# Three re-orderings in the feed-forward part of a two-layer decoder step: low parts of activation sums, low parts of the last down blocks, and normalised chunks

### What is the reference?

```python
def ffn_ple(x, p_l, l, prm):
    hn = rmsnorm(x, prm['g_ffn'][l])
    x = x + (jax.nn.silu(hn @ prm['w_ff1'][l]) * (hn @ prm['w_ff3'][l])) @ prm['w_ff2'][l]
    u = rmsnorm(x, prm['g_ple'][l])
    return x + jax.nn.sigmoid(u @ prm['w_ple_gate'][l]) * (p_l @ prm['w_ple_proj'][l])
# D_MODEL = 1024, D_FF = 2816, 520 tokens
```

### Which lines change?

The low (and high) parts of T2 and T3 are made before the gate of block 1 instead of after its hidden features; T4 stays. In the last down group the low parts of blocks 2 to 7 move from GpSimd to VectorE and, with their high parts, are made on 768 columns instead of 1024. On ScalarE the high parts of the normalised chunks start after the third projection eviction (`project(2)`) instead of the fifth, one after each eviction, and the split of the first two up blocks comes later in the list.

```diff
@@ gpsimd, ffn
                 pool.wait_ge(S("w_lo"), L["down"] + DL)
+                for b in (L["down"] + DL, L["down"] + DL + 1):
+                    low(b, b % 2)
+                pool.wait_ge(S("w_lo"), L["down"] + DN)
                 if l == 0:
-                    blocks(L["down"] + DL - 2, DN - DL + KC)
+                    blocks(L["down"] + DN - 2, KC)
...
@@ scalar
-            def high(b, s, slot_used=True):
+            def high(b, s, width=DM, slot_used=True):
...
-                act.activation(w_hi[:, s, :], w_raw[:, s, :], ACT.Copy).then_inc(S("w_hi"), 1)
+                act.activation(w_hi[:, s, 0:width], w_raw[:, s, 0:width], ACT.Copy).then_inc(S("w_hi"), 1)
@@ scalar, ffn
                 norm(3 * l + 1)
-                project(2)
-                project(3)
+                act.wait_ge(S("w_used"), L["proj"])
+                for o in range(2, 5):
+                    project(o)
+                    normal_high(o - 2)
                 high(L["up"], L["up"] % 2)
-                act.wait_ge(S("w_used"), L["proj"])
-                for o in range(4, KC):
+                for o in range(5, KC):
                     project(o)
-                    normal_high(o - 4)
+                    normal_high(o - 2)
                 high(L["up"] + 1, (L["up"] + 1) % 2)
-                for c in range(4, KC):
+                for c in range(KC - 2, KC):
                     normal_high(c)
                 for f in range(FS):
...
+                    elif f == FS - 3:
+                        for name in ("T2", "T3"):
+                            moving_high(name, 0)
+                            moving_high(name, 2)
                     high(b, b % 2)
                     gated(f)
                     if f == FS - 3:
-                        for name in ("T2", "T3", "T4"):
-                            moving_high(name, 0)
-                            moving_high(name, 2)
+                        moving_high("T4", 0)
+                        moving_high("T4", 2)
...
                 for m in range(KC):
                     b = L["down"] + DL + m + 2
-                    high(b, b % 2)
+                    high(b, b % 2, LAST_W if m < KC - 2 else DM)
@@ vector, ffn
                 def block_low(b):
-                    if b == L["down"]:
+                    if b in (L["down"], L["down"] + DL + 2):
                         dve.wait_ge(S("w_lo"), b)
                     dve.wait_ge(S("w_hi"), b + 1)
-                    s, n = b % 2, DM // 2
+                    s, n = b % 2, (DM if b < L["down"] + DL else LAST_W) // 2
...
+                    elif f == FS - 3:
+                        for name in ("T2", "T3"):
+                            moving_low(name, 0)
+                            moving_low(name, 2)
                     gated(f)
...
                     if f == FS - 3:
-                        for name in ("T2", "T3", "T4"):
-                            moving_low(name, 0)
-                            moving_low(name, 2)
+                        moving_low("T4", 0)
+                        moving_low("T4", 2)
...
                 for m in range(KC):
                     down(LAST, m)
+                    if m < KC - 2:
+                        block_low(L["down"] + DL + m + 2)
                     low(3 * l + 2, m)
                     add_squares(3 * l + 2, m)
```

More of the change, by code:

```diff
@@ L395, in build @@
         LAST = len(GROUPS) - 1
+        LAST_W = (FC - DL) * P
         def outputs_of_block(g):
@@ L2489, in block_low @@
                 def block_low(b):
-                    if b == L["down"]:
+                    if b in (L["down"], L["down"] + DL + 2):
                         dve.wait_ge(S("w_lo"), b)
                     dve.wait_ge(S("w_hi"), b + 1)
-                    s, n = b % 2, DM // 2
+                    s, n = b % 2, (DM if b < L["down"] + DL else LAST_W) // 2
                     dve.tensor_tensor(w_lo[:, s, 0:n], w_raw[:, s, 0:n], w_hi[:, s, 0:n].bitcast(F32), ALU.subtract)
-                    dve.tensor_tensor(w_lo[:, s, n:DM], w_raw[:, s, n:DM], w_hi[:, s, n:DM].bitcast(F32),
+                    dve.tensor_tensor(w_lo[:, s, n:2 * n], w_raw[:, s, n:2 * n], w_hi[:, s, n:2 * n].bitcast(F32),
                                       ALU.subtract).then_inc(S("w_lo"), 1)
```

### Where does the old version spend its time?

The page is one execution under the profiler, slowest core; times in us unless marked ns, Lnnn a source line. Parts: engine busy times, 40 slices in busy tenths (PEclk is TensorE's granted clock), DMA queues, the critical chain, the costliest instruction groups (busy, mean ns, idle before and its releaser), DMA issues.

```text
span 1501.9 us, 30164 instructions
## 1 busy us (share of the span) xinstructions
PE 1430.2 (95%) x11600; PEld 1347.7 (90%) x11600; DVE 961.4 (64%) x1721; ACT 760.4 (51%) x1365; POOL 654.9 (44%) x568
## 2 busy tenths in 40 slices
PE   7999987999899999999999998999889999999998
PEld 6999964798899999999999797779889999999998
DVE  4045456436787888876551796863567788788564
ACT  5242655436455555554563556662545555555454
POOL 4665774154423323235447477324451332333352
PEclk9999988999999999999999999999999999999999
DMA  5331443323222333212334232122322333232133
GB/s 170 101 99 58 153 153 94 99 88 123 85 90 95 112 99 98 96 53 78 99 96 122 83 95 78 51 78 81 116 90 81 99 113 96 93 109 92 43 93 100
DMA packets 57180, 144.58 MB, mean 96 GB/s; under 512 B 5545, under 2 KB 18373, under 8 KB 56534
## 3 DMA queue, kind: packets, MB, share of 16 engines
q1 hardware_dynamic: 54630, 134.04, 28.3%
q10 hardware_dynamic: 2416, 8.72, 1.6%
HBM read 135.97 MB, written 6.76 MB: 95 GB/s over the span
## 4 chain that ended last, share of the span: by engine, by line
PE 77%; DVE 8%; issue 5%; ACT 4%; DMA 2%; POOL 2%; SPq 0%; ACTq 0%; POOLq 0%; DVEq 0%
PE PS L958 26%; PE PS L1160 21%; PE PS L1178 15%; PE PS L1202 2%; PE PS L1258 2%; PE PS L1081 2%; PE PS L996 1%; PE PS L1059 1%; POOL w_lo L728 1%; PE PS L1068 1%; DVE t_lo L2424 1%; DMA kcA<-in_cache_k 1%; DMA w_raw<-in_w 1%; DVE xn L2395 1%; DVE act_lo L2418 1%
## 5 line engine op out<-in xcount | busy, mean ns | idle before, releaser
L728 POOL TENSOR_TENSOR w_lo<-w_raw,w_hi 128x512 fp32r<-128x512 f32 x220 | 301.7, 1393 | 378.3 <-ACT w_hi L1687 370.0
L958 PE MATMUL PS<-act_hi,w_hi 128*128 128x260 f32 x1248 | 358.8, 287 | 0.6 <-DVE act_lo L2753 0.5
L958 PE MATMUL PS<-act_lo,w_hi 128*128 128x260 f32 x1248 | 352.3, 282 | 0.0
L958 PE MATMUL PS<-act_hi,w_lo 128*128 128x260 f32 x1248 | 352.1, 282 | 0.0
L804 POOL TENSOR_TENSOR v_lo<-v_raw,v_hi 128x512 fp32r<-128x512 f32 x108 | 172.1, 1608 | 395.1 <-ACT v_hi L1846 395.1
L1687 ACT ACTIVATE w_hi<-w_raw 128x1024 fp32r<-128x1024 f32 x142 | 149.7, 1054 | 285.2 <-PE PS L958 221.0
L958 PEld LDWEIGHTS PS<-act_hi,w_hi 128*128 128x128 f32 x1248 | 234.8, 188 | 15.2 <-issue 13.0
L958 PEld LDWEIGHTS PS<-act_lo,w_hi 128*128 128x128 f32 x1248 | 234.9, 188 | 0.3
L958 PEld LDWEIGHTS PS<-act_hi,w_lo 128*128 128x128 f32 x1248 | 235.1, 188 | 0.0
L1178 PE MATMUL PS<-h_hi,w_hi 128*128 128x260 f32 x704 | 200.6, 285 | 5.6 <-POOL w_lo L728 5.6
L1178 PE MATMUL PS<-h_lo,w_hi 128*128 128x260 f32 x704 | 200.8, 285 | 0.0
(11 more groups left out here) (390 smaller groups left out, 3266.7 us busy)
## 6 DMA issues: line engine op xcount, KB each, us to landing
w_raw<-in_w SPq DMA_DIRECT2D x126, 512.0 KB, 3.7
v_raw<-in_w SPq DMA_DIRECT2D x72, 512.0 KB, 3.6
w_raw<-in_w SPq DMA_DIRECT2D x16, 384.0 KB, 3.1
kcA<-in_cache_k SPq DMA_DIRECT2D x8, 512.0 KB, 6.9
biasC<-scratch_rows SPq DMA_DIRECT2D x12, 256.0 KB
vcA<-in_cache_v SPq DMA_DIRECT2D x4, 512.0 KB, 5.4
kcC<-in_pool_k SPq DMA_DIRECT2D x16, 128.0 KB, 2.8
vcC<-in_pool_v SPq DMA_DIRECT2D x16, 128.0 KB, 2.2
```

The lines of the kernel that those rows point to most:

```text
L728: ins = pool.tensor_tensor(out[at], t[at], u[at], op)
L958: mm = pe.matmul(PS[:, 2 * place + half, 0:HALF], w[:, s, j * P:(j + 1) * P], r[:, c, cols], start=first and n == 0 and i == 0, stop=last ...
```

### How long did it take before?

| | before |
| --- | --- |
| time, median of 3 | 1504.43 us |
| the profiled execution: time, span | 1503.8 us, 1501.9 us |
| TensorE busy | 1430.2 us (95%) |
| VectorE, ScalarE, GpSimd busy | 961.4, 760.4, 654.9 us |
| granted TensorE clock, mean | 0.984 |
| chain that ended last | TensorE 77%, VectorE 8%, issue 5%, ScalarE 4% |
| low part of a weight block, GpSimd, 2 x 512 columns | 3.0 us for both in the last down group |
| low part of a weight block, VectorE, 512 columns | 684 ns (median) |
| VectorE idle in block 1 of layer 0 | 5.75 us, ending at 370.31 us |

### Faster or slower?

Faster: a run takes 1.2% less time than it did.

The kernel after took 1485.61 us (median of 4 runs, 1484.58 to 1486.72), the kernel before in the same comparison 1505.08 us (1502.3 to 1506.43). The ratio is 0.9876, with a 95% interval of 0.9864 to 0.9889: 19.5 us less. The forecast was 1480 us, with a range of 1474 to 1489.

The account below looks back on a forecast made before the run. TensorE was taken to bound the kernel nearly everywhere, so only its waits at three places of each layer could be regained. Terms of 7, 3.7 and 1.8 us sum to 12.5 us a layer, 25 in all: 1480 us, range 1474 to 1489.

Parts of the forecast that it names:

- The wait before block 3: Before block 3: TensorE's 5.7 us wait shrinks to a few tenths, perhaps 1 us, clock stays full; about 7 us a layer.
- The place that the four low parts moved to: In block 1: four low parts, 5.4 us, move into a stretch where VectorE idled 5.75 us.
- The last down group: Last down group: 2.8 us wait shortened by about 2 us, most of 1.7 us clock loss, small gaps; 3.7 us a layer.
- The normalised chunks: Block 0: earlier chunks remove 2.9 us of waits, later evictions and first up block return about 1; 1.8 us a layer.
- The other side: Moved low parts delay block 1's gate, block 0 starts late, waits change place: about 1506 us; 0.03 within 0.2%, 0.02 slower.

### Why was the prediction right in the total and wrong in its largest term?

The main cause of the 19.5 us is that TensorE waits less at three places of each layer. With each part of the change alone the kernel took 1495.28 us (low and high parts of T2 and T3 earlier), 1498.15 us (last down group) and 1499.4 us (normalised chunks), against 1504.88 us; the savings of 9.6, 6.7 and 5.5 us add up to 21.8 us, within the uncertainty of the whole. It is time that TensorE had lost: in the profiled runs, over both layers, waits before block 3 became 5.6 us shorter, waits in the last down group 4.2 us, the start of block 0 (the normalised chunks) about 3.7 us, and 4.0 us came from the clock in the last down group.

**The wait before block 3: the step that failed.** TensorE waits there until VectorE has read the gate product of block 2. The prediction put 7 us a layer on this place: a wait of 5.7 us down to at most 1 us, since four of six low parts, at a mean of 1.355 us each, leave VectorE's list ahead of that read, and then a full clock. The wait fell to 2.8 us only, and the clock still fell behind it: to 0.50 over 3.5 us in layer 1. The place gave 2.8 us a layer of wait and next to nothing of clock. The mean of 1.355 us was no cost of one low part. It was about 0.6 us for those that ran alone and 1.74 us for those beside GpSimd, and GpSimd's work, 8.1 us long, stayed where it was: what came next in VectorE's list, two low parts and two weight sums, moved into it and took 1.74, 1.74, 1.70 and 1.67 us. Four instructions ran slow there before the change and four after it, so VectorE's chain became 2.6 us shorter, not 5.4. With GpSimd's three low parts of the first weight quarters of block 4 put between the low parts of block 3's two weight blocks, VectorE's list untouched, the two sums took 0.68 and 0.69 us, the wait for VectorE was gone, the clock stayed full and the kernel took 1481.05 us; with the three behind both it took 1478.47 us, with no wait left before block 3 or in it. That is 7.1 us below the kernel after, most of the 8.3 us over both layers (14 us forecast, 5.7 us given) that the prediction had at this place and the change did not give.

The Trainium skill, page "SBUF — State Buffer", section "Who interferes with whom", states that a VectorE instruction with two SBUF inputs contends with a GpSimd instruction that reads SBUF, over a pair of memory ports that the two engines share under an exclusive lock. The times in the traces agree: the same sum takes 0.69 us alone and 1.7 us beside GpSimd. The lock itself no trace shows.

**Why the total held all the same.** The 8.3 us missing before block 3 would have left the forecast of 1480 us at about 1488 us, just inside the range. The last down group gave 1.4 us more than forecast, and 1.3 us of the median's gain lie outside the stretches of the feed-forward part that the change touches, which is within the scatter of the runs. So the total came out 5.5 us short of the 25 us forecast; that it lies well inside the range is in part luck.

**The place that the four low parts moved to.** The prediction said that they fit into 5.75 us in which VectorE idled in block 1. They took 3.62 us there and delayed nothing: VectorE still idled 2.21 us before its read of the gate of block 1.

**The last down group.** The forecast was 3.7 us a layer, from a wait of 2.8 us shortened by 2 us, most of the clock loss of 1.7 us, and gaps. The stretch from the first down product to the gate stage became 4.78 and 4.04 us shorter, the wait 0.7 us, the clock full, the low part 1.04 us against 1.03 us forecast. The mechanism held, with one correction: in the profiled runs, moving the low part to VectorE is not what most of it needs. With the 768 columns alone, on GpSimd, the wait was 2.1 and 1.6 us, the clock stayed full and the stretch was already 2.9 and 3.2 us shorter; by medians that kernel saved 3.6 us, with an interval of 1.2 to 5.7 us, which does not settle the shares.

**The normalised chunks.** Forecast 1.8 us a layer, 2.9 us of waits removed less 1 us given back by later evictions and the first up block; TensorE reached the end of block 2 earlier by 1.7 and 1.9 us. The wait for low parts fell by 1.6 us, and the later evictions cost 0.5 us. Block 0 itself took 9.7 us before and 7.5 us after in both layers: besides the listed waits, shorter pauses between its chunks went too.

**The other side.** The way to a slower time was that waits only change place. In one place a part of this happened: the slow VectorE instructions changed place, from low parts to weight sums, which is where the time missing before block 3 lay. In these stretches no wait grew by more than 0.5 us.

### What carries over to other kernels?

When instructions are moved out of a chain on VectorE, first see what GpSimd does at that time: an average over slow and fast ones is not what one of them costs, and what follows in the list may take their place beside GpSimd. Moving GpSimd's work, which nobody needed soon, gave 7.1 us more here; its place in the list must be checked against every block that waits behind it. Behind a wait of TensorE like these, count the time at half clock too: shortening a wait from 2.8 us to 2.1 and 1.6 us saved about 3 us each time in the profiled run.

### What did the runs show of the hardware?

The length of a wait did not settle the clock behind it. The granted clock is one of two levels, 1.2 and 2.4 GHz. Behind waits of 5.5 to 5.7 us before block 3 it fell in all eight traced places, with a block of 96 matmuls taking 13.0 to 14.5 us against 11.5 us at the full level. Behind waits of 2.7 and 2.8 us it fell in nine of ten: 0.75 over 6.7 us in the last down group of the kernel before, 0.50 over 3.5 us before block 3 in layer 1 of the kernel after; but in layer 0 of the kernel with T2 and T3 moved alone it stayed at 1.00 after 2.7 us. Behind waits of 2.3 us at the start of block 0 it fell in two of eight (0.59 over 4.2 us, 0.62 over 4.5 us). Behind waits of 1.5, 1.6 and 2.1 us in these stretches it stayed full. That does not make them safe: in the attention part of layer 1, which no kernel here changes, the clock was 0.51 from 940.7 to 947.7 us in the kernel before, and in the 2.8 us ahead of that TensorE was busy 1.12 us, with no wait over 1.4 us. What decides no run here tells; in the kernel with T2 and T3 moved alone, whose wait before block 3 was 2.7 us in both layers, it made 1.6 us of difference between them.
